# Attention and convolution norm of blocks 2 to 8 moved into the expert stage of an encoder step

## What was changed

Phase B keeps only blocks 0 and 1, and copies keys, values, queries and convolution of the others to DRAM. In phase C one attention head of block p runs beside eight gathers, in steps given by the index of the gather; its eight heads take 64 of a block's 128 gathers, after a slot for the convolution norm. The ring has seven places. The gate is ACT's Silu in place of maximum, exponential, sum, reciprocal and product. The first weights of the routing are loaded during phase B. The last 26 taps of the sample's convolution on POOL fall into the turn of block 1, the last 18 of them behind the root of block 0's mean square, and the sample's convolution is copied to DRAM behind the last tap.

```diff
 def build
-    d.x1 = nc.dram_tensor("x1_rows", (P, s.D), F32, kind="Internal").ap()
-    d.xn2 = nc.dram_tensor("xn2_rows", (P, s.D), F32, kind="Internal").ap()
-    d.catT = nc.dram_tensor("cat_turned", (s.NB + 1, P, s.DCH, P), F32, kind="Internal").ap()
+    d.keysT = nc.dram_tensor("keys_turned", (s.H, s.HD + 1, s.NKB * P), F32, kind="Internal").ap()
+    d.values = nc.dram_tensor("values_by_head", (s.H, P, s.NKB * s.HD), F32, kind="Internal").ap()
+    d.queries = nc.dram_tensor("queries_rows", (s.NB + 1, P, s.DA), F32, kind="Internal").ap()
+    d.convT = nc.dram_tensor("conv_turned", (s.NB + 1, P, s.CCH * P), F32, kind="Internal").ap()
...
 def phase_b
+        BLOCKS = 2
-        BLOCKS = s.NB + 1
...
+            sp.dma_start(d.keysT.rearrange("h e t -> e h t"), c.keysT[:, :, :]).then_inc(spilled, 16)
+            for h in range(H):
+                sp.dma_start(d.values[h].rearrange("p (b e) -> p b e", e=s.HD),
+                             c.values[:, :, h * s.HD:(h + 1) * s.HD]).then_inc(spilled, 16)
+            sp.dma_start(d.queries[2:s.NB + 1].rearrange("b p n -> p b n"), c.queries[:, 2:s.NB + 1, :]).then_inc(spilled, 16)
...
+            sp.wait_ge(taps_done, 1)
+            sp.dma_start(d.convT[s.NB].rearrange("p (c t) -> p c t", t=P),
+                         c.convT[:, :, s.NB * P:(s.NB + 1) * P]).then_inc(spilled, 16)
...
+                    ins = nc.scalar.activation(catT[b][:, s.CCH + i, :], ps[:, T_, i * P:(i + 1) * P], ACT.Silu,
                                                bias=c.ln_b[:, i:i + 1], scale=c.ln_g[:, i:i + 1])
...
 def phase_c
-        RING = 8
+        RING = 7
...
+        def window(n, k):
+            w = K * n + k - (3 * K + 12)
+            p = w // (K * PH) + 2
+            return (p, w % (K * PH)) if w >= 0 and p <= s.NB else (None, None)
+        def head_at(n, k, offset):
+            p, w = window(n, k)
+            if p is not None and w >= 13 + offset and (w - 13 - offset) % 8 == 0 and (w - 13 - offset) // 8 < H:
+                return p, (w - 13 - offset) // 8
+            return None
...
+            def load_head(p, h):                                   # SP
+                done, (nkb, kb0) = ahead_of(p) + h, keys_of(p)
...
+                sp.dma_start(a_q[:, :], d.queries[p, :, h * s.HD:(h + 1) * s.HD]).then_inc(a_q_here, 16)
...
+                sp.dma_start(a_keys[0:s.HD + 1, 0:nkb * P], d.keysT[h, :, kb0 * P:(kb0 + nkb) * P]).then_inc(a_keys_here, 16)
...
+                sp.dma_start(a_values[:, 0:nkb, :].rearrange("p b e -> p (b e)"),
+                             d.values[h, :, kb0 * s.HD:(kb0 + nkb) * s.HD]).then_inc(a_values_here, 16)
+            def load_gains():
+                sp.dma_start(gf[:, :], d.g_final.partition_broadcast(P)).then_inc(gf_here, 16)
...
+                    if k % 2:                                      # PE, after its matmuls of gather k
+                        if head_at(n, k, -4):
+                            head_query(*head_at(n, k, -4))
...
+                        if head_at(n, k, 8):
+                            head_weighed(*head_at(n, k, 8))
+                        if head_at(n, k, 0):
+                            head_scores(*head_at(n, k, 0))
+                        if head_at(n, k, 6):
+                            head_turned(*head_at(n, k, 6))
...
+            def gelu_table():                                      # ACT
+                if backs[0] > 0:
+                    act.wait_ge(gelu_back, backs[0])
+                nc.scalar.activation(back[:, :], g.neg_half[:, :], ACT.Gelu).then_inc(gelu_back, 1)
+                backs[0] += 1
...
+            def head_exp(p, h):
+                m, width = ahead_of(p) + h, keys_of(p)[0] * P
+                act.wait_ge(a_top_ready, m + 1)
+                nc.scalar.activation(a_scores[:, 0:width], a_scores[:, 0:width], ACT.Exp, bias=a_ntop,
+                                     accum_out=a_sum).then_inc(a_p_ready, 1)
...
+                    if head_at(n, k, 8):
+                        head_turned_out(*head_at(n, k, 8))
+                    if head_at(n, k, 10):
+                        head_out(*head_at(n, k, 10))
+                    if head_at(n, k, 4):
+                        head_exp(*head_at(n, k, 4))
+                        if i != NGROUPS - 2:
+                            gelu_table()
...
+                    if head_at(n, k, 4):                           # DVE, after its dot product of gather k
+                        head_top(*head_at(n, k, 4))
+                    if head_at(n, k, 5):
+                        head_negated(*head_at(n, k, 5))
+                    if head_at(n, k, 7):
+                        head_normed(*head_at(n, k, 7))
...
```

More of the change, by code:

```diff
@@ L110, in build, with kept, sb, caches @@
         g.neg_half = ctx.enter_context(nc.sbuf_tensor("neg_half", [P, 1], F32))
+        g.cum = ctx.enter_context(nc.sbuf_tensor("cum", [P, s.NB + 1, s.H], F32))
+        g.vecT = ctx.enter_context(nc.sbuf_tensor("vecT", [P, s.DCH + 3 * s.CCH], F32))
         g.w_out = ctx.enter_context(nc.sbuf_tensor("w_out_sb", [P, s.DCH, s.D], F32))
         g.ps = ctx.enter_context(nc.psum_tensor("ps", [P, 8, BANK], F32))
-        g.cat_stored = [ctx.enter_context(nc.semaphore(f"cat_stored{i}")) for i in range(2)]
+        g.b_dw, g.ln_g, g.ln_b = (g.vecT[:, s.DCH + i * s.CCH:s.DCH + (i + 1) * s.CCH] for i in range(3))
         with ExitStack() as mix:
-            c = caches(nc, s, mix)
+            c = caches(nc, s, g, mix)
             phase_a(nc, s, d, g, c)
+            kept(nc, s, g, ctx)
             phase_b(nc, s, d, g, c)
         phase_c(nc, s, d, g)
-def caches(nc, s, ctx):
+def kept(nc, s, g, ctx):
+    def sb(name, shape):
+        return ctx.enter_context(nc.sbuf_tensor(name, shape, F32))
+    g.mask = sb("mask", [P, P])
+    g.x1 = sb("x1_c", [P, 2, s.D])
+    g.xn = sb("xn_c", [P, 2, s.D])
+    g.catT = sb("catT_c", [P, s.DCH, P])
+    g.sub_keys = sb("w_pq_last", [P, s.DCH, 2 * s.HALF])
+    g.w_pq = [sb(f"w_pq_{h}", [P, s.DCH, 2 * s.HALF]) for h in range(2)]
+    g.w_pq_here = [ctx.enter_context(nc.semaphore(f"w_pq_here{h}")) for h in range(s.PH)]
+    g.keys_here = ctx.enter_context(nc.semaphore("keys_here"))
+def caches(nc, s, g, ctx):
     c = Named()
     def sb(name, shape):
-        return ctx.enter_context(nc.sbuf_tensor(name, shape, F32))
+        return ctx.enter_context(nc.sbuf_tensor(name, shape, F32, side="right"))
     c.keysT = sb("keysT", [s.HD + 1, s.H, s.NKB * P])
@@ L611, in sem @@
             return ctx.enter_context(nc.semaphore(name))
-        HALF = BANK // P
         assert s.CCH == 4 and s.DA == BANK and s.H == 8
[L616 to L625, removed]
+        H = s.H
+        BLOCKS = 2
+        HEADS = H * BLOCKS
+        W = 2 * P
+        w_out, mask = g.w_out, g.mask
+        x1, xn = g.x1[:, 0, :], g.xn[:, 0, :]
+        qT = sb("qT_b", [s.HD + 1, 2, H, P])
+        scores = sb("scores", [P, 4, W])
+        probs = sb("probs", [P, 4, W])
+        probsT = sb("probsT", [P, 4, W])
+        top = sb("row_max", [P, H])
+        ntop = sb("neg_row_max", [P, H])
+        rs = sb("row_sum", [P, H])
+        rinv = sb("row_sum_inv", [P, H])
         stats = sb("ln_stats", [P, 6])
@@ L677, in turned_units @@
[L677 to L681, removed]
-        def turned_at(n):
[L684 to L696, removed]
+        S_, PR_, PT_, O_, T_ = 0, (3, 7), 4, 6, 7
@@ L699, in ahead, with scores_at, width_of, conv_taps @@
+        def scores_at(n):
+            return ps[:, S_ + n % 3, 0:W]
+        def turned_at(n):
+            return ps[:, PT_ + n % 2, 0:W]
+        def width_of(n):
+            return (n // H + 1) * P
         def ahead(n):
-            far = n + 3
-            near = n < 0 or not wide(n)
-            return min(far if near and not wide(min(far, HEADS - 1)) else n + 2, HEADS - 1)
+            return min(n + 3, HEADS - 1)
+        def conv_taps(b):
+            return range(0, 5) if b == 0 else range(5, s.TAPS)
@@ L706, in conv_at @@
         def conv_at(b, head):
-            return head if b < s.NB else head - 2
+            return head if b == 0 else head - 2
         block = ctx.enter_context(nc.Block())
@@ L729, in _, with load_queries @@
-            sp.wait_ge(x1_stored, 16)
-            sp.wait_ge(xn_stored, 16)
+            def load_queries(h):
+                sp.dma_start(g.w_pq[h][:, :, :],
+                             d.w_pq[0][:, 2 * h * s.HALF:2 * (h + 1) * s.HALF].rearrange("(c p) n -> p c n", p=P)
+                             ).then_inc(g.w_pq_here[h], 16)
+            keys = g.sub_keys[:, :, :].rearrange("p a (b e) -> p (a b) e", e=s.HALF)
+            load_queries(0)
+            for p in range(2):
+                sp.dma_start(keys[:, p * s.PH:(p + 1) * s.PH, :], d.sub_keys[0, p].rearrange("h k e -> k h e")).then_inc(g.keys_here, 16)
@@ L753, in _ @@
                 nc.gpsimd.tensor_tensor(out=lnr[:, :], in0=var[:, :], in1=g.neg_half[:, :], op=ALU.pow).then_inc(lnr_ready, 1)
```

(205 more changed lines are left out.)

320 lines of the change are left out of this document (149 added, 171 removed).

## The program it belongs to

```python
s = q_blk @ k.T + cq - c_k                      # 8 heads of 64, causal
attn = softmax(s) @ v
y = depthwise_conv(a * sigmoid(gate), 31 taps)
conv = silu(layer_norm(y + b_dw) * ln_g + ln_b)
x = x + concat(attn, conv) @ w_out              # 1024 x 1024
xb = rms_norm(x, g_ffn)
# PEER, for each row and each of 8 heads
s = (xb @ w_pq) @ sub_keys;  expert = top 16 of the sums of two top-16 lists
act = softmax(best) * gelu(xb . u_emb[expert])
x = x + act . v_emb[expert]
y = rms_norm(x, g_final)
```

## Where the time went without the edit

| what | value |
|---|---|
| median of 3 runs | 3469.31 us (3468.28 to 3472.31) |
| profiled execution, span | 3471.7 us |
| busy: PE, DVE, POOL, ACT | 2483.2, 2488.9, 1454.8, 996.6 us |
| traffic | 1198.43 MB, 1140.92 of it by the gathers' queue |
| plain transfers (q1) | 55.13 MB, 4.6% of 16 engines' span |
| GELU table loads after Exp | 72, 1283 ns each |
| landing of one gather | 12.6 us, median |

### Its profile

How to read it: one execution, slowest core, us unless ns; L and a number is a source line. 1 busy time by engine, 2 the same in 40 slices (tenths; PEclk the granted TensorE clock), 3 DMA queues, 4 the chain that set the end, 5 groups by cost and what they waited for, 6 DMA issues and landing times. The chain is left out here.

```text
span 3471.7 us, 41167 instructions
## 1 busy us (share of the span) xinstructions
PE 2483.2 (72%) x13379; PEld 1018.3 (29%) x13379; DVE 2488.9 (72%) x6867; ACT 996.6 (29%) x2816; POOL 1454.8 (42%) x1266
## 2 busy tenths in 40 slices
PE   7999889676667666766766676667666766766764
PEld 4444666422222222222222222222222222222221
DVE  4888678677677767776776777777777766767885
ACT  3333444322232222222222222222222222222331
POOL 2333231144444444444444444444444444535443
PEclk9999889798888888888888888878888888888877
DMA  4000200799999999999999999999999999999997
GB/s 154 27 24 21 75 31 19 276 421 421 420 412 419 420 413 418 415 416 417 416 415 416 411 412 418 419 413 416 417 419 414 413 419 416 402 366 421 413 421 328
DMA packets 194557, 1198.43 MB, mean 345 GB/s; under 512 B 31051, under 2 KB 41379, under 8 KB 55102
## 3 DMA queue, kind: packets, MB, share of 16 engines
q0 software_dynamic: 156672, 1140.92, 79.8%
q1 hardware_dynamic: 37694, 55.13, 4.6%
HBM read 1181.14 MB, written 14.84 MB: 344 GB/s over the span
## 5 line engine op out<-in xcount | busy, mean ns | idle before, releaser
L1311 PE MATMUL ps<-uv_rows,diag 64*64 64x512 f32 x8704 | 1355.1, 748 | 898.7 <-ACT diag L1433 896.9
L1220 POOL DMA_INDIRECT uv_rows<-in_uv_emb,experts x1088 | 1287.0, 1183 | 1510.2 <-PE ps L1311 1304.2
L1582 DVE CUSTOM_DVE_ANT_0 uv_rows<-uv_rows,xn_c 128x1024 f32<-128x1024 f32 x1088 | 1332.7, 1225 | 740.1 <-DMA uv_rows<-in_uv_emb,experts 734.7
L1311 PEld LDWEIGHTS ps<-uv_rows,diag 64*64 64x64 f32 x8704 | 325.4, 154 | 1638.8 <-ACT diag L1433 1206.7
L1425 ACT ACTIVATE gelu_c<-dots 128x2 f32<-128x2 f32 x544 | 110.7, 204 | 1754.1 <-DVE dots L1582 1753.9
L1433 ACT ACTIVATE diag<-ident_twice,act_c 128x64 f32<-128x64 f32 x1088 | 319.2, 340 | 286.6 <-DVE act_c L1599 285.9
L1274 PE MATMUL ps<-w_pq_sb,xnT_c 128*128 128x256 f32 x1152 | 350.5, 435 | 1.2 <-ACT xnT_c L1395 1.2
L1274 PEld LDWEIGHTS ps<-w_pq_sb,xnT_c 128*128 128x128 f32 x1152 | 223.0, 211 | 270.5 <-issue 246.8
L577 DVE SCALAR_TENSOR_TENSOR convT<-w_out_sb,tapsT,convT 128x128 f32 (+1 forms) x960 | 252.8, 343 | 0.0
L517 PE MATMUL ps<-w_in_sb,w_out_sb 128*128 128x512 f32 (+1 forms) x656 | 241.7, 524 | 12.2 <-ACT w_out_sb L403 12.2
L339 POOL TENSOR_TENSOR rstd_a<-ms_a,neg_half 128x1 f32<-128x1 f32 x9 | 85.6, 9509 | 181.1 <-ACT ms_a L384 181.1
(11 more groups left out here) (208 smaller groups left out, 2100.9 us busy)
## 6 DMA issues: line engine op xcount, KB each, us to landing
uv_rows<-in_uv_emb,experts POOLq DMA_INDIRECT x1088, 12.6
w_in_sb<-in_w_in SPq DMA_DIRECT2D x4, 2048.0 KB, 11.7
w_pq_sb<-in_w_pq SPq DMA_DIRECT2D x8, 1024.0 KB, 12.0
cat_turned<-catT SPq DMA_DIRECT2D x9, 512.0 KB, 2.6
w_out_sb<-in_x_prompt SPq DMA_DIRECT2D x8, 512.0 KB, 3.6
w_out_sb<-in_w_out SPq DMA_DIRECT2D x1, 4096.0 KB, 16.0
catT_c<-cat_turned SPq DMA_DIRECT2D x8, 512.0 KB, 8.0
out<-x_c SPq DMA_DIRECT2D x8, 512.0 KB, 8.2
```

The source lines that it names most:

```text
L1220: nc.gpsimd.indirect_dma_start(out=rows[:, m % RING, :], out_offset=None, in_=d.uv_emb[0], in_offset=bass.IndirectOffsetOnAxis(ap=experts[ ...
L1311: ins = pe.matmul(ps[dst, 2 * x + half, :], diag[src, (m + i) % DIAGS, :], rows[src, (m + i) % RING, cols], start=first, stop=last)
L1582: nc.vector.tensor_tensor_reduce(out=row, in0=row, in1=xn[:, block_of(n) % 2, :], scale=1.0, scalar=0.0, op0=ALU.mult, op1=ALU.add, accum_ ...
```

## Measured

The edit saved 1.7% of the run time.

The kernel after takes 3410.6 us (median of 4 runs, 3408.3 to 3412.6) against 3469.5 us: the ratio is 0.9826, with a 95% interval of 0.9812 to 0.9840, so it is 1.7% or 59 us faster. The range held the time; the centre was 21 us too low.

The account below looks back on a forecast made before the run. The prediction took the expert stage to be held by its transfers (DMA share 1.01, 415 GB/s). It summed 3469 - 185 (start) + 60 (transfers) + 45 (stalls) = 3389 us and predicted 3390 us, between 3320 and 3470.

Parts of the forecast that it names:

- The direction: Blocks 2 to 8 move from the stage with DMA nearly empty under the expert stage: faster by over 0.2%, chance 0.85.
- The start: Before the expert stage: block 1 ends near 420 us, first gather at 470 to 475 us, 185 us earlier.
- The transfers: In the expert stage: 21 MB more behind a saturated DMA, 51 us at 415 GB/s, about 60 with small packets.
- The stalls: In the expert stage: PE full near block 7, ACT's table swaps twice per head, ring of seven places; 45 us lost.

## Looking back

### Why the prediction was right, and which step failed

**The direction.** The forecast was that attention would leave a stretch in which the DMA engines are idle and be carried under a stretch that transfers hold, so that the start would be earlier by much more than the stage would grow. That held: the first gather came 178.6 us earlier, the stage from there to the end grew by 117.6 us, and the kernel went from 3469.5 to 3410.6 us.

**The start, forecast 185 us earlier.** It was 178.6. Block 1's turn, which closes with the mean square of block 0, ended at 428.6 us, not near 420; the 18 convolution taps that follow on POOL took 27.7 us instead of 25 (1.5 us each and not 1.4, which the trace of the kernel before also has) and ended at 456.3; the routing of the first head took another 24.0, up to 480.3. The mechanism was read rightly from POOL's timeline, and the term missed by 6 us. PE stood idle for 31 us ahead of the routing, so the taps are wholly on the path.

**The transfers, forecast at 60 us.** This is the first step that failed: it priced every added byte alike, at the stage's 415 GB/s with a little on top for small packets. The bytes were even fewer than assumed, 18.6 MB instead of 21 (34.08 less 15.49 on the queue of plain transfers), 45 us at 415 GB/s. But when the heads 1 to 7 of each block used the keys and values of head 0, which took 16.2 MB of loads away, the kernel took 3328.4 us, 82 us less. The loads of the values, on all 128 partitions, cost 18.7 us for 8.03 MB (3347.1 less 3328.4), the price of their bytes. The loads of the keys, on partitions 0 to 64, cost 63.5 us for 8.16 MB (3410.6 less 3347.1), more than three times that. So the term had the bytes about right and the price of the keys' bytes wrong.

**The main cause of the gain** is the start, 178.6 us earlier. **The main cause of what was lost of it** beyond the bytes is where the keys are written. With 64 rows of each later head's keys on partitions 0 to 63 the kernel took 3410.9 us; with the same rows on partitions 32 to 95 it took 3364.7. These 46 us are all of the excess: 3364.7 lies 17.6 us above the run without those key loads (3347.1), so spread over both halves of the partitions the keys cost 2.2 us per MB, the same as the values. While the keys are written into the lower half, the gathers, which write all 128 partitions, are slowed: with the keys on partitions 0 to 63, their 8 KB packets that began within 0.4 us after a wide packet of the keys (2.5 to 3.5 KB) took 412 ns on average, against 321 at other moments, and with the keys on partitions 32 to 95 they took 324. In sum the gathers' packets took 51 us more of the engines' time after the change (96.3% of 2930.4 us against 98.5% of 2812.8), and 39 of such microseconds came back with the move to partitions 32 to 95. The number of rows (65, which 16 does not divide) is not the cause in the lower half, since 64 rows behaved as 65 do, and one load written as 64 rows and 1 row brought nothing (3411.3 us).

The Trainium skill has this under "SBUF — State Buffer", section "Door 1: The DMA port swizzle": the DMA side of the memory has 16 ports, partitions 0 to 63 reach only eight of them, and partitions 0 to 127 all; by its formula 32 to 95 reach all sixteen too. The trace agrees: 3410.9 us with partitions 0 to 63, 3364.7 with 32 to 95. The page's 218 GB/s for eight ports would give, as an estimate, 37 us for the 8.16 MB of keys; the measured 63.5 us decide. The Trainium skill's page "DMA: Bandwidth & Descriptors", section "Why a DMA increments its semaphore by 16 and not by 1", says that the number of engines of such a load is the largest up to 16 that divides its rows, so 13 for 65 rows. The packet counts agree: leaving out 49 loads of 65 rows took 3822 packets off the queue of plain transfers (72547 less 68725), 78 for each, which are its 65 rows and 13 more; with 64 rows it is 80 for each, 64 and 16. Going from 13 engines to 16 in this way brought nothing (3410.9 us).

**The stalls, forecast at 45 us.** This step failed too. It feared that PE would be full near block 7 and that the heads' work would hold up the gathers. PE was busy for 77% of that stretch, and computing one block of keys instead of up to eight, with all loads in place, took 68 us of work from PE and 43 from DVE and left the time at 3411.7 us. A ring of seven places in the kernel before costs 5 us (3473.95 against 3468.9). What each head does whatever its width (the table swaps, the waits of its chain) no run took away. It lies somewhere in the 30 us of growth that are left when the loads of keys and values (82) and the ring (5) are taken off.

So the stage grew by 117.6 us where the two terms together had 105, and that closeness is partly luck: the loads of keys and values alone took 82 us where all transfers had 60, while the stalls, as an estimate from the same runs, came to between 5 us (the ring alone) and 35 (the ring and all that was not taken apart), where they had 45. With the 6 us of the start the total missed by 21 us.

What stays open: of the 117.6 us, 82 are the heads' loads of keys and values beyond the first of each block and 5 the ring; the remaining 30 (queries, convolution, the first heads, the gains seven times, less the halves no longer read, and the heads' fixed steps) were not taken apart. The Silu gate was not tried alone, nor eight places with the new traffic. Whether the kernel can keep its keys on partitions of both halves and still be right was not tried either: in the run with partitions 32 to 95 the heads 1 to 7 computed with head 0's keys. And the packet records don't name the partitions written, so they do not show whether only the gathers' packets for the lower half were slowed.

### What to carry to other kernels

When work moves under a stage that transfers hold, look first at what it transfers: here the engines had room (PE 72% busy) and the attention's work by width cost nothing, while its loads cost 82 us. Price these one by one, by the partitions that they touch and not by their bytes alone. A load on the lower half of the partitions beside transfers that use all of them cost here three times the price of its bytes, and a good part of that showed as slower packets of the other queue. When the DMA share stays full while GB/s fall, as here (1.01, from 415 to 404), compare each queue's share times the stretch, before and after: a queue whose packets are the same but took longer points to what was added beside it.

### What the runs showed of the hardware that was not expected

Loads onto the lower half of the partitions slow the gathers beside them: 8.16 MB on partitions 0 to 64 cost 63.5 us, 7.8 us per MB, and 2.2 us per MB when spread over partitions 32 to 95. A 3.5 KB packet of the keys took 191 ns on partitions 0 to 63 and 148 ns on 32 to 95, and a gather's 8 KB packet begun right behind a wide one of the keys 412 and 324 ns. The ring's eighth place was worth only 5 us: with seven in the kernel before, a gather landed 10.1 us after its issue instead of 12.6 (median), so the missing place shortened the queue and hardly the flow. And ACT's table loads in the expert stage rose from 143 to 214 at 1283 ns each, 91 us more; ACT was busy for a third of the span, and whether a part of the 30 open us is theirs was not tried.
